# Turning the projection's input rows on VectorE, loaded in quarters, instead of on TensorE

## The chip, the cores and the metric

The kernel runs on one core of one Trainium2 chip, as one launch. The metric is the device time of the launch in microseconds (us). Its engines are TensorE (PE, with its weight loads as PEld), VectorE (DVE), ScalarE (ACT), GpSimd (POOL) and SyncE (SP); SP issues nearly all of the DMAs of the stage in question. All data is 32-bit float.

## The reference, cut to what matters

One layer of a decoder trunk: RMSNorm, one input projection (1024 to 2380 columns), sparse attention beside an SSD scan, an output projection, and a mixture of experts. The change touches only the first two lines of this:

```python
def rmsnorm(x, w):
    xf = x.astype(jnp.float32)
    y = xf * lax.rsqrt(jnp.mean(xf * xf, axis=-1, keepdims=True) + EPS)
    return (y * w.astype(jnp.float32)).astype(x.dtype)

def project(xn, w_in):
    points = np.cumsum(SPLIT_SIZES)[:-1].tolist()
    return jnp.split(xn @ w_in, points, axis=-1)
# q, k, v, indexer q / k / weights, z, x/B/C (then a causal conv of width 4 and SiLU), dt
# indexer: top 256 keys of each query by relu(q_idx . k_idx) * w_idx, for 2048 prompt rows
# bias: rel_bias[rel_bucket(distance)], one column of 383 distances for each of 8 heads
```

x_prompt is 2048 rows of 1024, x_sample 32 rows.

## The kernel before, in words

The launch is a row of stages, each a block with its own semaphores; a stage starts when the one before it has ended on all engines. The first large stage is `project` (profile lines 204 to 870).

*Tiles and loops.* The 2048 rows go in four groups g of 512 (`GW`), each of four tiles s of 128. `x` holds a group's rows, `xT` the same turned (128 partitions of the contraction dimension, 8 blocks k), `w` all of w_in (8 blocks k, 9.75 MB), loaded once by 24 DMAs: 8 for columns 0 to 511 (`w_q`), 8 for 512 to 1091 (`w_a`), 8 for 1092 to 2379 (`w_b`). There is one `x` and one `xT`, so a group's turned rows can be written only when the products of the group before have read them.

*One group.* Fourteen chunks m of 128 output columns (`chunk`, L779, columns by rows, written to the PSUM banks `cm[0]` and `cm[1]` in turn), then four times the row products of a tile (`token_major`: L800 into `rw`, L805 into `zp`). ACT empties each chunk (`evac`, L677); the first four (m 0 to 3) go through the two buffers `stage` to DRAM as `qT`, so `evac` of m = 2 waits for the DMA of m = 0 (`st_out`). A chunk u may start on TensorE once chunk u-2 has been emptied. The last six chunks feed a causal convolution, even ones on DVE, odd ones on POOL (L408 to L418), then a SiLU on ACT (L682). DVE empties the row products (`row_out`, L477 to L481), ACT the z part (`z_copy`, L688).

*The search beside it.* While group g is projected, the index scores of group g-1 are made (L793, L697, L500), and a binary search over their bits finds the 256th largest: `steps` of DVE and ACT in turn (L504, L529 and L703), given out over chunks and row tiles by the tables `BESIDE` and `ROWS` (group 2: 4, 4 and 3 steps behind its first three row tiles; group 3: 2 behind each). `masks` on DVE ends a group's search; for group 1's keys it runs at the start of group 3, and SP stores them (L334) before it issues what follows.

*Norm and turn.* At the end of a group ACT squares and sums each row of the next one (`squares`, L653, 128x1024 each), DVE makes the mean (L446), POOL the power -1/2 (L398) and the product with it (L401). Then TensorE turns each tile in 8 transposes through `tp` (L760), and DVE takes them out, times norm1_w (L452). Only then does the next group's first chunk start. The 32 sample rows go the same way behind group 3, then 112 products (L861), copies, turns and a small convolution (L613 to L640).

*Start.* SP issues four x loads, the parameters, then w. TensorE makes 8 bias products (L812) for `skew`, two before and six behind the first turns, each emptied by DVE (L575) before the next but one.

The order on each engine is the order of the code; nothing is planned at run time. SP's DMAs stand in one queue (q1). Two later stages hold forms that the change brings into this one: L2333 loads a block of w_out through a view `(q k j) f -> k q j f` with q = 4, and L2632 and L2637 load rows in quarters that L2785 and L2793 turn on DVE.

## Time and profile before

| | us |
|---|---|
| median of 3 runs | 3433.72 (3431.33 to 3434.21) |
| the profiled execution, its own time | 3425.01 |
| its span | 3423.2 |
| TensorE busy | 2802.8 (82%) |
| DVE busy | 1616.9 (47%) |
| ACT busy | 1040.9 (30%) |
| POOL busy | 814.5 (24%) |

The span runs from the first to the last instruction of the profiled execution. `project` ends near 789 us of it. A busy share is an average over all stages; what one stage waits for is read from its own stretch. In the rows "L779" is line 779 of the kernel; "xN" counts instructions, and a 32-bit product of TensorE stands as two records.

### The profile page before, as it was taken

The numbers are of one execution on the slowest core, as the hardware profiler recorded it, in microseconds if no ns is written. First come the engines' busy times: TensorE is split into PE (matmuls) and PEld (weight loads), VectorE is DVE, ScalarE is ACT, GpSimd is POOL, SyncE is SP. The second block draws the span as 40 slices with busy tenths as digits, with TensorE's granted clock in tenths as the row PEclk, the third lists the DMA queues.
The fourth block names the chain that finished last, engine by engine and source line by source line (L and its number), as shares of the span: only waits on it lengthen the run. The fifth ranks groups of instructions, "written<-read, shape, count | busy, mean of one in ns | idle before, by whom it ended". The sixth has DMA issues, their size and how long they took to land. (4 is left out here: it accounts for less than half of the span.)

```text
span 3423.2 us, 43104 instructions
## 1 busy us (share of the span) xinstructions
PE 2802.8 (82%) x14178; PEld 1368.1 (40%) x14179; DVE 1616.9 (47%) x3740; ACT 1040.9 (30%) x1887; POOL 814.5 (24%) x940
## 2 busy tenths in 40 slices
PE   7999997987955766786785678997899999999970
PEld 3545454353532334554554444444233333333320
DVE  1136477786856678887663333445111111111117
ACT  1123263563334569874453220010000000000002
POOL 1404031123540323223223220000211111111125
PEclk9999998988867868898998779998999999999995
DMA  5010101012341101100003645641788677886758
GB/s 204 29 47 29 55 20 54 10 36 73 107 127 47 45 29 33 36 29 13 13 11 107 207 144 155 206 156 66 261 292 301 229 252 278 308 295 237 265 187 337
DMA packets 239488, 456.08 MB, mean 133 GB/s; under 512 B 39212, under 2 KB 92958, under 8 KB 239342
## 3 DMA queue, kind: packets, MB, share of 16 engines
q1 hardware_dynamic: 195838, 334.50, 28.3%
q0 software_dynamic: 27872, 89.48, 8.4%
q10 hardware_dynamic: 15632, 30.29, 2.3%
q8 instruction: 75, 1.23, 0.2%
q14 instruction: 71, 0.58, 0.1%
HBM read 368.53 MB, written 85.65 MB: 133 GB/s over the span
## 5 line engine op out<-in xcount | busy, mean ns | idle before, releaser
L779 PE MATMUL pj_cm<-pj_xT,pj_w 128*64 128x512 f32 (+1 forms) x1216 | 395.9, 601 | 5.8 <-ACT pj_xst L677 3.2
L3039 DVE TENSOR_TENSOR ex_hid<-ex_sg,ex_pgu 128x256 f32<-128x256 f32 x83 | 34.9, 421 | 587.1 <-ACT ex_sg L2999 587.1
L3068 PE MATMUL ex_pgu<-pre_down_wgu,ex_xT 128*64 128x512 f32 x1312 | 293.4, 600 | 13.7 <-DVE ex_xT L3035 13.7
L3068 PE MATMUL ex_pgu<-ex_wgu,ex_xT 128*64 128x512 f32 x1344 | 297.7, 595 | 0.7 <-issue 0.7
L2221 PE MATMUL ap_SB<-keep_kT,ap_qs 64*128 64x512 f32 (+3 forms) x640 | 172.6, 633 | 107.6 <-DVE ap_m L2153 79.3
L779 PEld LDWEIGHTS pj_cm<-pj_xT,pj_w 128*64 128x64 f32 (+1 forms) x1216 | 153.5, 163 | 240.6 <-issue 230.7
L2232 PE MATMUL ap_TB<-keep_const,ap_L 128*128 128x128 f32 x1088 | 175.9, 305 | 71.2 <-ACT ap_PT L2014 48.5
L2002 ACT ACTIVATE ap_L<-ap_L,ap_nm 128x128 f32<-128x128 f32 (+15 forms) x128 | 153.2, 1197 | 198.0 <-DVE ap_nm L2158 187.4
L2232 PEld LDWEIGHTS ap_TB<-keep_const,ap_L 128*128 128x128 f32 x1088 | 129.4, 153 | 151.7 <-ACT ap_L L2002 63.0
L2991 POOL DMA_INDIRECT ex_xg<-xn,ex_cur x168 | 161.0, 959 | 104.2 <-issue 104.2
L703 ACT ACTIVATE se_U<-se_sc,se_cand 128x512 bf16<-128x512 f32 (+4 forms) x141 | 162.1, 1151 | 60.3 <-DVEq L525 60.2
L2014 ACT ACTIVATE ap_PT<-ap_TB 128x512 f32<-128x512 f32 (+3 forms) x320 | 155.6, 529 | 73.0 <-PE ap_TB L2232 71.8
L504 DVE TENSOR_SCALAR_CACHE_REDUCE se_U<-se_sc,se_cand 128x384 bf16<-128x384 f32 (+7 forms) x162 | 165.0, 1050 | 12.6
L2241 PE MATMUL ap_OB<-ap_PT,keep_V 128*64 128x128 f32 x2176 | 153.1, 301 | 20.8 <-ACT ap_PT L2014 20.8
L3003 ACT ACTIVATE ex_hT<-ex_ph 128x256 f32<-128x256 f32 x83 | 31.8, 383 | 441.3 <-issue 440.3
L3068 PEld LDWEIGHTS ex_pgu<-pre_down_wgu,ex_xT 128*64 128x64 f32 x1312 | 91.2, 138 | 186.7 <-issue 172.7
L3068 PEld LDWEIGHTS ex_pgu<-ex_wgu,ex_xT 128*64 128x64 f32 x1344 | 92.9, 137 | 175.7 <-issue 175.7
L2988 POOL COPY ex_cur<-pre_rows 128x2 int32 x84 | 15.4, 183 | 618.8 <-DVE ex_xT L3035 618.6
L2241 PEld LDWEIGHTS ap_OB<-ap_PT,keep_V 128*64 128x64 f32 x2176 | 136.2, 153 | 61.2 <-ACT ap_PT L2014 40.9
L2999 ACT ACTIVATE ex_sg<-ex_pgu 128x256 f32<-128x256 f32 x83 | 31.8, 383 | 404.2 <-PE ex_pgu L3068 404.2
L3084 PE MATMUL ex_py<-ex_wd,ex_hT 128*64 128x512 f32 x672 | 151.4, 592 | 2.3 <-ACT ex_hT L3003 2.3
L3084 PE MATMUL ex_py<-pre_down_wd,ex_hT 128*64 128x512 f32 x656 | 147.7, 592 | 0.0
(552 smaller groups left out, 4649.8 us busy)
## 6 DMA issues: line engine op xcount, KB each, us to landing
pre_down_wgu<-in_w_gate SPq DMA_DIRECT2D x16, 2048.0 KB
pre_down_wgu<-in_w_up SPq DMA_DIRECT2D x16, 2048.0 KB
pre_down_wd<-in_w_down SPq DMA_DIRECT2D x16, 2048.0 KB, 9.4
ex_wgu<-in_w_gate SPq DMA_DIRECT2D x16, 2048.0 KB
ex_wgu<-in_w_up SPq DMA_DIRECT2D x16, 2048.0 KB
ex_wd<-in_w_down SPq DMA_DIRECT2D x16, 2048.0 KB
yslot<-ex_y ACTq DMA_DIRECT2D x166, 128.0 KB, 6.4
pj_x<-in_x_prompt SPq DMA_DIRECT2D x16, 512.0 KB, 5.3
```

Of the source, the lines that this page charges most:

```text
L504: v.tensor_scalar(hits[s][:, 0:keys(h, s)], row_of(h, s), cand[:, s:s + 1].bitcast(F32), None, op, ALU.add, accum_out=cnt[:, s:s + 1])
L703: act_e.activation(hits[s][:, 0:keys(h, s)], row_of(h, s), ACT.Sign, bias=cand[:, s:s + 1].bitcast(F32), scale=-1.0, accum_out=cnt[:, s:s ...
L779: mm = pe.matmul(cm[u % 2][cols * n:cols * n + cols, 0:width_], w[:, k, c0:c0 + cols], xT[:, k, 0:width_], start=(k == 0), stop=(k == KD - 1))
L2002: s_.activation(L[:, u % 2, e, 0:n], L[:, u % 2, e, 0:n], ACT.Exp, bias=nm[:, h:h + 1], accum_out=rs[:, i % 2, h:h + 1]).then_inc(exp_ok, 1)
L2014: s_.activation(PT[:, e, o:o + w], TB[t % 2][:, 0:w], ACT.Copy).then_inc(pt_ok, 1)
L2221: pe.matmul(SB[:, 2 * (use % 2) + e, 0:w], qs[hs, i % 2, c, :], keep["kT"][hs, o:o + w], start=True, stop=True).then_inc(s_ok, 1)
L2232: mm = pe.transpose(TB[t % 2][:, j:j + P], L[:, u % 2, e, o + j:o + j + P], ident)
L2241: mm = pe.matmul(OB[HD * e:HD * e + HD, P * c:P * c + P], keep["V"][:, kb, HD * e:HD * e + HD], PT[:, e, P * kb:P * kb + P], start=(kb == ...
L2991: pool.indirect_dma_start(xg[:, hh, :], None, quarters, bass.IndirectOffsetOnAxis(ap=cur[:, hh:hh + 1], axis=0)).then_inc(sm["xg_in"], 16)
L3039: v.tensor_tensor(hid[:], sg[:], pgu[:, DE // 2:DE], ALU.mult).then_inc(sm["hid_ok"], 1)
L3068: mm = pe.matmul(pgu[BR * t:BR * t + BR, :], xT[:, k, :, :], wgu[par][:, k, :, 256 * t:256 * t + 256], start=(k == 0), stop=(k == KD - 1))
L3084: mm = pe.matmul(py[BR * t:BR * t + BR, :], hT[:, k % 2, k // 2, :], wd[par][:, k, 512 * t:512 * t + 512], start=(k == 0), stop=(k == 3))
```

## The change: what it does

1. Rows are loaded in quarters: partition 32q+i of `x` holds, of rows i, 32+i, 64+i and 96+i, columns 256q to 256q+255. That is four DMAs for each tile instead of one. `norm1_w` is loaded the same way, spread to 32 partitions by each of four DMAs.
2. One DVE transpose (in 32x32 blocks) then gives the tile of `xT`; block k of `xT` now holds columns 256q+32k+j on partition 32q+j, so the rows of w_in are loaded in that order, through a view with q = 4 outermost. TensorE's transposes and DVE's L452 go.
3. Squares: ACT sums four quarter rows of each tile (16 operations for a group instead of 4), now behind chunk 4 of the group before. A 0/1 product on TensorE (`same_row`, at chunk 8) adds the four partitions of a row; DVE makes the mean at chunk 9.
4. POOL multiplies by rstd and by norm1_w in two operations for each tile, ahead of its last convolution of the group. For group 0 DVE does both in one operation for each quarter.
5. DVE turns tile s-1 of the next group behind `row_out` of tile s, and the last one behind that; the sample rows behind tile 2 of group 3.
6. Six of the eight bias products stand between the first three chunks of group 0; the skew stores stand behind the four qT stores.

```diff
 @block.sync
+            def load_rows(s, src):
+                groups = src.shape[0] // 32
+                for q in range(4):
+                    sp.dma_start(x[32 * q:32 * q + 32, s, 0:256 * groups].rearrange("p (h c) -> p h c", h=groups),
+                                 src[:, 256 * q:256 * q + 256].rearrange("(h i) c -> i h c", i=32)).then_inc(x_in[s], 16)
             for s in range(GROUP):
-                sp.dma_start(x[:, s, :], xp[0, s * P:(s + 1) * P, :]).then_inc(x_in[s], 16)
+                load_rows(s, xp[0, s * P:(s + 1) * P, :])
-            sp.dma_start(n1[:], io["norm1_w"][0].rearrange("(k p) -> p k", p=P), ...).then_inc(par_in, 16)
+            for q in range(4):
+                sp.dma_start(n1[32 * q:32 * q + 32, :], io["norm1_w"][0:1, 256 * q:256 * q + 256].to_broadcast([32, D // 4])).then_inc(par_in, 16)
+            w_rows = io["w_in"][0].rearrange("(q k j) c -> k q j c", q=4, j=32)
             for k in range(KD):
-                sp.dma_start(w[:, k, 0:512], io["w_in"][0, k * P:(k + 1) * P, 0:512]).then_inc(w_q, 16)
+                sp.dma_start(w[:, k, 0:512], w_rows[k][:, :, 0:512]).then_inc(w_q, 16)
...
-                sp.dma_start(w[:, k, 512:Z0], io["w_in"][0, k * P:(k + 1) * P, 512:Z0]).then_inc(w_a, 16)
+                sp.dma_start(w[:, k, 512:Z0], w_rows[k][:, :, 512:Z0]).then_inc(w_a, 16)
...
-                sp.dma_start(w[:, k, Z0:IN_DIM], io["w_in"][0, k * P:(k + 1) * P, Z0:IN_DIM]).then_inc(w_b, 16)
+                sp.dma_start(w[:, k, Z0:IN_DIM], w_rows[k][:, :, Z0:IN_DIM]).then_inc(w_b, 16)
...
+                if g == 0:
+                    sp.wait_ge(vec_cp, HEADS)
+                    for h in range(HEADS):
+                        sp.dma_start(io["skew"][h]..., vec[:, h, :]).then_inc(skew_w, 16)
 @block.gpsimd
+            def normalise(g, subs, groups):
+                powers(g, 4 * (subs - 1) + groups)
+                each = [P, groups, D // 4]
                 for s in range(subs):
-                    pool.tensor_scalar(x[0:parts, s, :], x[0:parts, s, :], rstd[0:parts, s:s + 1], None, ALU.mult).then_inc(normed, 1)
+                    here = x[:, s, 0:256 * groups].rearrange("p (h c) -> p h c", h=groups)
+                    pool.tensor_tensor(here, here, bc(rstd[:, 4 * s:4 * s + groups].unsqueeze(2), each), ALU.mult)
+                    pool.drain()
+                    pool.tensor_tensor(here, here, bc(n1[:].unsqueeze(1), each), ALU.mult).then_inc(normed, 1)
...
                 for m in range(1, CT, 2):
+                    if m == CT - 1:
+                        normalise(g + 1, GROUP if g + 1 < NG else 1, 4 if g + 1 < NG else 1)
                     conv(g, m)
 @block.vector
+            def turn(g, s, groups):
+                if g:
+                    v.wait_ge(normed, 1 + (g - 1) * GROUP + s + 1)
+                    v.wait_ge(z_done, (g - 1) * GROUP + s + 1)
+                v.transpose(xT[:, :, s * P:s * P + 32 * groups].rearrange("p k (h i) -> p h k i", i=32),
+                            x[:, s, 0:256 * groups].rearrange("p (h k j) -> p h k j", h=groups, j=32)).then_inc(turned, 1)
...
+            for s in range(GROUP):
+                for h in range(4):
+                    here = x[:, s, 256 * h:256 * h + 256]
+                    v.scalar_tensor_tensor(here, here, rstd[:, 4 * s + h:4 * s + h + 1], n1[:], ALU.mult, ALU.mult)
+                v.drain()
+                turn(0, s, 4)
...
                 for s in range(GROUP):
                     row_out(g * GROUP + s, s, P)
+                    if s and g + 1 < NG:
+                        turn(g + 1, s - 1, 4)
+                    if s == 2 and g + 1 == NG:
+                        turn(NG, 0, 1)
                     if g:
                         steps(h, *steps_rows(g, s))
+                if g + 1 < NG:
+                    turn(g + 1, GROUP - 1, 4)
 @block.scalar
+            def squares(g, subs, groups):
...
+                    act_e.wait_ge(x_in[s], 64 * g + 64)
+                    for h in range(groups):
+                        part = slice(256 * h, 256 * h + 256)
+                        act_e.activation(junk[:, part], x[:, s, part], ACT.Square, accum_out=ssq[:, 4 * s + h:4 * s + h + 1]).then_inc(sq, 1)
...
+                    if m == 4:
+                        squares(g + 1, GROUP if g + 1 < NG else 1, 4 if g + 1 < NG else 1)
 @block.tensor
+            def sums(g, cols):
+                pe.wait_ge(sq, 4 * GROUP * g + cols)
+                if g:
+                    pe.wait_ge(mean, g)
+                pe.matmul(tp[0][:, 0:cols], keep["same_row"], ssq[:, 0:cols], start=True, stop=True).then_inc(summed, 1)
...
             for g in range(NG):
-                if g:
-                    for s in range(GROUP):
-                        turn(g * GROUP + s, s, P)
-                pe.wait_ge(xt_ready, (g + 1) * (2 * GROUP) + FREE)
+                pe.wait_ge(turned, (g + 1) * GROUP)
...
+                    if g == 0 and m < 3:
+                        bias_rows(2 * m + 2)
```

## Rows read from the trace of the kernel before

**Rows 1.** The page's first lines: span, and busy time by engine
```profile
span 3423.2 us, 43104 instructions
PE 2802.8 (82%) x14178; PEld 1368.1 (40%) x14179; DVE 1616.9 (47%) x3740; ACT 1040.9 (30%) x1887; POOL 814.5 (24%) x940
```
**Rows 2.** Timeline, start of group 0: start, us, engine, line
```profile
5.70 1.76 SPq L313 DMA_DIRECT2D pj_x<-in_x_prompt  x4
9.17 4.64 SPq L318 DMA_DIRECT2D pj_w<-in_w_in  x8
38.87 36.72 PE L779 MATMUL pj_cm<-pj_xT,pj_w 128*64 128x512 f32 x143
```
**Rows 3.** Timeline: ACT's first two emptied chunks of group 0, and the qT stores of SP
```profile
48.41 0.60 ACT L677 ACTIVATE pj_stage<-pj_cm 128x512 f32<-128x512 f32 x1 [33.97 <-PE pj_cm L779]
49.03 20.92 SPq L351 DMA_DIRECT2D qT<-pj_stage  x4
55.27 0.60 ACT L677 ACTIVATE pj_stage<-pj_cm 128x512 f32<-128x512 f32 x1 [6.27 <-PE pj_cm L779]
```
**Rows 4.** Timeline of TensorE between groups 0 and 1, and 1 and 2
```profile
188.33 7.11 PE L805 MATMUL pj_zp<-pj_w,pj_xT 128*128 128x512 f32 x16
201.77 3.65 PE L779 MATMUL pj_cm<-pj_xT,pj_w 128*64 128x512 f32 x16 [0.85 <-DVE pj_xT L452]
334.91 7.19 PE L800 MATMUL pj_rw<-pj_w,pj_xT 128*128 128x256 f32 x48 [2.73 <-DVE keep_dtr L481]
```
**Rows 5.** Stretches: us; PE, PEld, DVE, ACT, POOL busy; PEclk, DMA share, GB/s
```profile
14.00:20.00 6.00, 3.68 (x8) 1.95 (x9) 0.92 (x3) 0.44 (x2) 4.72 (x3) 1.00 1.05 393
24.00:28.00 4.00, 2.30 (x11) 1.89 (x11) 2.07 (x3) 0.00 (x0) 3.62 (x2) 1.00 0.89 94
2028.00:2032.00 4.00, 3.68 (x18) 3.12 (x17) 2.19 (x3) 2.54 (x6) 0.00 (x0) 0.50 0.26 93
```
**Rows 6.** DMAs by line: L2333's four, and the landing of L322's four
```profile
L2333 SPq DMA_DIRECT2D pre_wo<-in_w_out x4: 529/546/602, 1951.3 to 2021.9; - x4
L322 SPq DMA_DIRECT2D pj_cw<-in_conv_w x4: 447/2144/2525, 18.0 to 23.2; - x4
DMA to landing us min/median/max: 4.0/7.1/8.1
```
**Rows 7.** Groups and lines that stand for the new operations
```profile
L2637 SPq DMA_DIRECT2D mo_xq<-xn x68: 303/432/860, 2088.7 to 2366.7; - x68
L2793 DVE STREAM_TRANSPOSE mo_xnT<-mo_xq 128x1024 f32<-128x1024 f32 x16 | 19.3, 1208 | 0.2
L990 POOL TENSOR_TENSOR sp_tridA<-keep_const,keep_dA 128x1024 f32<-128x1024 f32 x17 | 35.4, 2083 | 56.9 <-PE sp_seg L1196 45.4 <-DVEq L1102 11.5
L500 DVE SCALAR_TENSOR_TENSOR se_sc<-se_U,keep_widx,se_sc 128x256 f32<-128x256 f32 x12 | 5.8, 485 | 4.8 <-ACT se_U L697 3.9
L697 ACT ACTIVATE se_U<-pj_rw 128x256 f32<-128x256 f32 x6 | 2.0, 396 | 0.0
L812 PE MATMUL pj_zp<-keep_const,se_sc 32*128 32x384 f32 x16 | 10.9, 860 | 16.3 <-DVE se_sc L440 15.1 <-DVE se_U L575 1.2
```
**Rows 8.** Timeline, end of group 2, and SP at the start of group 3
```profile
486.48 0.19 POOL L408 COPY pj_xst<-pj_halo 128x3 f32<-128x3 f32 x1
505.59 0.63 ACT L682 ACTIVATE pj_act<-pj_act 128x512 f32<-128x512 f32 x1 [1.12 <-POOL pj_act L418]
512.22 1.04 ACT L703 ACTIVATE se_U<-se_sc,se_cand 128x896 bf16<-128x896 f32 x1 [0.58 <-DVEq L525]
557.10 24.25 PE L779 MATMUL pj_cm<-pj_xT,pj_w 128*64 128x512 f32 x112 [0.87 <-DVE pj_xT L452]
591.00 6.38 SPq L351 DMA_DIRECT2D qT<-pj_stage  x4
```
**Rows 9.** Timeline of DVE, end of the stage
```profile
776.86 0.22 DVE L532 SCALAR_TENSOR_TENSOR se_ub<-se_took,se_bits_i,se_ub 128x4 int32<-128x4 int32 x1
782.17 0.28 DVE L616 COPY keep_V<-pj_rw 32x128 f32<-32x128 f32 x1 [2.02 <-PE pj_rw L861]
```

More of the change, by code:

```diff
@@ L421, in conv @@
                 ins.then_inc(conved_p, 1)
-            normalise(0, P, GROUP)
+            powers(0, 4 * GROUP)
+            pool.wait_ge(par_in, 16 * 6)
             pool.wait_ge(bits_in, 16 * 6)
@@ L440, in _, with means @@
             v.tensor_copy(rbb, bc(rb[:].unsqueeze(2), [BUCKETS, HEADS, P])).then_inc(rb_ok, 1)
[L441 removed]
             v.sem_inc(rw_free, FREE)
[L444 to L454 removed]
+            def means(g, cols):
+                v.wait_ge(summed, g + 1)
+                v.tensor_scalar(ms[:, 0:cols], tp[0][:, 0:cols], 1.0 / D, EPS, ALU.mult, ALU.add).then_inc(mean, 1)
+            def turn(g, s, groups):
[4 more added lines that the diff above has]
+                            x[:, s, 0:256 * groups].rearrange("p (h k j) -> p h k j", h=groups, j=32)).then_inc(turned, 1)
             def conv(g, m):
@@ L590, in _ @@
                         steps(h, *steps_beside(g, m))
+                    if m == 9:
+                        means(g + 1, 4 * GROUP if g + 1 < NG else 1)
                     if m in (9, 11, 13):
@@ L605, in _ @@
             v.tensor_copy(xdec[:, :, :, 0:3], cm[1][:, 0:CT * 3 * DEC_B].rearrange("p (m b j) -> p m b j", m=CT, j=3)).then_inc(st_copied, 1)
-            means(NG, DEC, NG * GROUP + 1)
             last = sum(BESIDE[NG - 1]) + sum(ROWS[NG - 1])
-            steps(NG - 2, last, last + 2)
-            turned_out(NG, DEC, 1)
-            steps(NG - 2, last + 2, last + 4)
+            steps(NG - 2, last, last + 4)
             n = NG * GROUP
@@ L705, in steps @@
                     act_e.drain().then_inc(acnt_ok, 1)
-            squares(0, P, GROUP)
+            squares(0, GROUP, 4)
             for g in range(NG):
@@ L726, in _ @@
                 silu(g, CT - 1)
-                if g + 1 < NG:
-                    squares(g + 1, P, GROUP)
                 for s in range(GROUP):
@@ L732, in _ @@
                         steps(h, *steps_rows(g, s))
-            squares(NG, DEC, 1)
             last = sum(BESIDE[NG - 1]) + sum(ROWS[NG - 1])
@@ L753, in _, with bias_rows @@
             ident = keep["ident"]
-            def turn(n, s, parts):
-                pe.wait_ge(normed, n + 2)
-                for hf in range(2):
-                    pe.wait_ge(xt_ready, 2 * n + hf + 1)
-                    for k in range(4):
-                        mm = pe.transpose(tp[hf][:, k * P:k * P + parts], x[0:parts, s, (4 * hf + k) * P:(4 * hf + k + 1) * P],
-                                          ident[0:parts, 0:parts])
-                    mm.then_inc(turned, 1)
+            def sums(g, cols):
[3 more added lines that the diff above has]
+                pe.matmul(tp[0][:, 0:cols], keep["same_row"], ssq[:, 0:cols], start=True, stop=True).then_inc(summed, 1)
+            def bias_rows(h):
+                if h >= 2:
+                    pe.wait_ge(vec_cp, h - 1)
+                pe.matmul(zp[h % 2][:, 0:384], rbb[:, h, :], keep["bucket_prompt"][0:BUCKETS, :], start=True, stop=True).then_inc(vec_ok, 1)
             def chan_cols(m):
@@ L806, in token_major @@
                 mm.then_inc(z_done, 1)
+            sums(0, 4 * GROUP)
             pe.wait_ge(rb_ok, 1)
-            for h in range(HEADS):
-                if h >= 2:
-                    pe.wait_ge(vec_cp, h - 1)
-                pe.matmul(zp[h % 2][:, 0:384], rbb[:, h, :], keep["bucket_prompt"][0:BUCKETS, :], start=True, stop=True).then_inc(vec_ok, 1)
-                if h == 1:
-                    for s in range(GROUP):
-                        turn(s, s, P)
+            bias_rows(0)
+            bias_rows(1)
             for g in range(NG):
-                if g:
-                    for s in range(GROUP):
-                        turn(g * GROUP + s, s, P)
-                pe.wait_ge(xt_ready, (g + 1) * (2 * GROUP) + FREE)
+                pe.wait_ge(turned, (g + 1) * GROUP)
                 if g:
@@ L831, in _ @@
                     blocks = blocks_beside(g, m)
+                    if m == 8:
+                        sums(g + 1, 4 * GROUP if g + 1 < NG else 1)
                     chunk(g, CHUNKS[m], GW, 0, KD // 2)
+                    if g == 0 and m < 3:
+                        bias_rows(2 * m + 2)
                     for s, kc in blocks[0:1]:
@@ L835, in _ @@
                     chunk(g, CHUNKS[m], GW, KD // 2, KD)
+                    if g == 0 and m < 3:
+                        bias_rows(2 * m + 3)
                     for s, kc in blocks[1:]:
@@ L851, in _ @@
             mm.then_inc(st_turned, 1)
-            turn(n, 0, DEC)
-            pe.wait_ge(xt_ready, 2 * n + 2 + FREE)
+            pe.wait_ge(turned, n + 1)
             pe.wait_ge(rw_free, FREE + n)
```

57 lines of the change are left out of this document (17 added, 40 removed).

## The prediction

> **What bounds the kernel now.** I read the page first [rows 1]: TensorE is busy 82% of the span, the rest far less. `project` ends near 789 us, and everything that the change touches lies in it, so I went through its timeline by engine. In group 0 TensorE begins at 38.87 [rows 2] and then runs without a gap: the first chunk is emptied at 48.41, the next at 55.27, 6.86 us later [rows 3], and the row products run up to the turns. Groups 1 and 2 are bound by TensorE too, with DVE's row copies behind the masks the only wait (2.73 us at 334.91) [rows 4]. At the end of group 2 the search of DVE and ACT is behind TensorE, and from there DVE sets the end: the turns, then the masks, then SP's stores, then qT [rows 8]. At the end of the stage the last search steps end at 777.08 and the last copies of the sample rows begin at 782.17, behind products that began late [rows 9]. So the TensorE time saved counts in groups 0 and 1, DVE and ACT time in group 2, and the queue of SP wherever something waits for a landing.
>
> **The change, part by part.**
>
> *Loading w, the term that decides.* The 24 loads of w now read through a view whose outermost dimension is 4 (q). The trace holds this form: L2333, four loads of w_out, 512 KB each [rows 6]. Behind the last of them, issued at 2021.9, when nothing else moves, the DMA share is 0.26 and the rate 93 GB/s, where the loads of w at 14 to 20 us, with 128 outermost, have a share of 1.05 and 393 GB/s [rows 5]. A share of 0.26 of 16 engines is 4 engines: one load of this form runs on four, at a quarter of 393, 98 GB/s. The trace has no two such loads in flight at once, so whether the next load takes other engines is not seen; I take the same four, since each of the four moved alike and nothing in the rows speaks of a rotation.
>
> The Trainium skill ("DMA: Bandwidth & Descriptors", "Why a DMA increments its semaphore by 16 and not by 1") says that a DMA uses the largest number of engines up to 16 that divides the outermost dimensions of both sides, and that on SP's queue these are the lowest-numbered ones. By that rule 4 and 128 give 4, with which the share of 0.26 agrees [rows 5], and all 24 loads share one set of four; that second half no row shows.
>
> Timing. x now takes 16 issues of 0.43 us, the median of the same form [rows 7], from 5.70 [rows 2], so to 12.6; six small parameter loads make it 15.4 for the first load of w. I let its bytes start at 17. w_q is 1024 rows x 512 x 4 B = 2.10 MB: 21.3 us, landed at 38.3. w_a (580 columns, 2.38 MB) 24.2 us: 62.5. The conv_w loads are made of 4-byte pieces: in their stretch (24 to 28) the rate fell to 94 GB/s at a share of 0.89 [rows 5]; about 4 us: 66.5. w_b (1288 columns, 5.28 MB) 53.8 us: 120.3.
>
> *What waits for it.* DVE is ready before w_q: last x landed about 15, ACT's sixteen squares of 128x256 at 0.396 [rows 7] plus reading the sums end about 17.5, sums, mean and power (about 1 us) 20.5, then 16 products of DVE at up to 0.485 and 4 turns of 1.21 [rows 7], 12.6 us: about 33, bounded by 35. So group 0 starts at 38.3 on w_q, as before on the bias products (38.87). Six bias products move in between the chunks, 0.65 us each by their pairs of records (group mean 0.86 of overlapping records) [rows 7]; they lie before chunk 4, whose start is set otherwise.
>
> SP's queue is worked off in order. The sign: conv_w, 3 KB a load, needed a median of 7.1 us to land while w was ahead of it [rows 6]. Behind w_b now stand the x loads of group 1 (2.10 MB at 393, 5.3 us: 125.6) and then qT(0) and qT(1), landed about 126.5. ACT cannot empty chunk 2 into `stage` before qT(0) has landed, and chunk 4 cannot start before chunk 2 is emptied: 127.2. Before, chunk 4 started at 55.27 + 2 x 6.86 = 69.0 [rows 3]. That is +58.2. TensorE has then idled for over 50 us; the first chunk behind an idle took 48.4 - 38.87 = 9.5 us against 6.86 [rows 2, 3], +2.6. **Group 0: +60.8.** w_a (62.5) and w_b (120.3) are both in before they are needed then.
>
> *Turns between groups 0 and 1.* From the end of the last z product (188.33 + 6.95 = 195.28) to the next chunk at 201.77 are 6.5 us of 32 transposes and L452 [rows 4]. What is late next is the last tile: its DVE turn waits for that product, 1.21 [rows 7] and two semaphores, 1.5. **-5.0.** POOL's work on the rows is in time: 1 us and 8 operations of 2.08 (L990, same shape) [rows 7], 17.7 us, ahead of its last convolution, against over 55 us of row products. It delays that convolution by 17 us; in group 0 nothing but the SiLU and z_copy stands behind it, with 20 us to spare.
>
> *Between groups 1 and 2.* The same 5.0. Squares on ACT behind chunk 4 (6.5 us) are made up by chunk 9, since ACT has 1.3 us to spare a chunk. But POOL's 17.7 us now run beside DVE's masks, and what is behind the masks is the wait of 2.73 at 334.91 [rows 4]. DVE operations with two inputs beside POOL are stretched in places; I charge 2.4, bounds 0 and 4.5. **-2.6.** The Trainium skill ("SBUF — State Buffer", "Who interferes with whom") has a lock between a GpSimd operation that reads SBUF and a DVE operation with two SBUF inputs. By that the charge would be most of the upper bound; no row separates it here.
>
> *Between groups 2 and 3.* ACT loses 1.4 by the squares at chunk 4 that it has not made up by chunk 9, and DVE gains the wait for squares that stood behind the last convolution. But POOL starts on the rows at 486.5 + 1.6 [rows 8], takes 17.7 plus 0.5, and its last convolution (10.7 us) ends at 517 instead of 505.5. The SiLU behind it (505.59 before) is ahead of z_copy and of the search steps on ACT: the first step is at 518.3 instead of 512.22, +6.1 [rows 8]. Two turns inside the chain add 2.4, the POOL work that no longer runs beside the steps returns 1.5; the end then has two turns of 1.21 instead of 7.2 us of turns with TensorE. Chunk 0 of group 3 at 558.7 instead of 557.10: **+1.6**; with 2.6 us for each POOL operation it would be +5, without any delay by POOL -5.
>
> *Start of group 3.* Four loads instead of one for the sample rows stand ahead of qT(0), issued at 591.00, on which ACT and TensorE wait: three more issues of about 0.4, **+1.2** [rows 7, 8].
>
> *End.* The sample rows are turned already, so their 112 products (13.0 us) lie beside the last four search steps. These are late next: they end at 777.08 less 0.5 for mean and L452. The copies then follow without the wait: 2.7 us of them, so what began at 782.17 begins at 778. **-4.6** [rows 9], bounds -3 and -6.
>
> Sum: 60.8 - 5.0 - 2.6 + 1.6 + 1.2 - 4.6 = +51.4. The profiled execution took 3425.0, 1.8 more than its span; so 3476.4. The median of the runs shown is 3433.7, 8.7 above the profiled one; against it the forecast is **3485 us**.
>
> **Rivals.**
>
> *A: successive narrow loads run on different engines.* Then 24 loads in flight fill all 16 and w arrives as before. For it: nothing in the rows excludes it, as no two were in flight at once. Against: every load of this form seen got four, and nothing shows a choice. Then group 0 starts by DVE at 34 with 3.9 of bias products behind it, against 38.87: -1.0, and the sum is -1.0 - 9.4 = -10.4: 3423. This is the case on the other side; it decides as soon as the mean DMA share between 17 and 40 us is above about 0.7.
>
> *B: four engines, but the stores are not held behind the loads.* Then w_b (120.3) binds, at chunk 8, where 38.3 + 3.9 + 2.6 + 55 = 99.8 would be due. Six chunks and a slow start from 120.8 end at 164.6 instead of 137.6: +27, in all +17.6: 3451. Against: the 7.1 us of conv_w.
>
> *C: four engines at less than a quarter.* 93 GB/s as in the row itself gives w 104.8 us instead of 99.3, +5.5; more if rows of 2 KB cost more than the 4 KB rows of w_out. At 80 GB/s +22: 3507.
>
> *D: the quarters of x or the many operations on ACT, DVE and POOL cost more.* POOL at the upper price in groups 1 and 2 is +7: 3492, inside the range.
>
> **How the numbers follow.** The forecast with D 0.68, A 0.17, B 0.10, C beyond 3505 0.05. The forecast's own range: the rate (93 to 98) +5.5, start of w +-2, POOL +4 and -7, end +-1.5: 3472 to 3500. To hold 8 in 10 it takes in B below and part of C above and leaves out A: 3446 to 3506. The measurement tells 0.2%, 6.9 us, from no change. A is faster in 0.12 and the same in 0.05; all else is slower, 0.83.
>
> **What would show it.** DMA share near 0.25 and about 98 GB/s between 17 and 120 us; TensorE idle some 50 us before chunk 4 of group 0, released by ACT writing `stage`, and this by the DMA of qT; qT's time to land above 60 us. If instead the idle is before chunk 8, it is B; if there is none, A. The gaps between groups should shrink from 6.5 to 1.5 us at the first two, the first search step behind group 2's rows come 6 us later in its group, DVE's turns measure 1.21 and POOL's row operations about 2.1 each. Wrong would be: w landing at full rate, or POOL operations so long that TensorE waits for `turned` in groups 1 and 2 by more than 3 us.

## The result, and the profile after

The changed kernel takes 3504.22 us (median of 8 runs, 3499.11 to 3512.81) where the kernel before took 3431.19 beside it (8 runs, 3426.04 to 3434.59): 1.0214 times as long, 95% interval 1.0202 to 1.0227. The forecast was 3485, with 3446 to 3506 as its range.

The page of the changed kernel, span and busy times (before: [rows 1]):

```profile
span 3503.1 us, 43027 instructions
PE 2794.8 (80%) x14052; PEld 1360.1 (39%) x14053; DVE 1640.6 (47%) x3739; ACT 1049.6 (30%) x1983; POOL 827.5 (24%) x949
```

The span is 79.9 us longer although TensorE works 8 us less. DVE has 24 us more and POOL 13; part of that is operations that take longer than before, as is seen below. (The profiled execution of the kernel before was 6 us faster than its median; by the medians the difference is 73.0 us.)

Its timeline at the start of group 0, SP's queue (an engine name that ends in q marks the issue on a queue, and the duration is what the xN issues took together; a bracket at the end of a row holds the idle time of the engine before it and what ended it; before: [rows 2, 3]):

```profile
5.47 7.46 SPq L318 DMA_DIRECT2D pj_x<-in_x_prompt  x16
15.77 12.95 SPq L329 DMA_DIRECT2D pj_w<-in_w_in  x8
28.76 22.76 SPq L331 DMA_DIRECT2D pj_w<-in_w_in  x8
51.57 12.23 SPq L333 DMA_DIRECT2D pj_cw<-in_conv_w  x4
65.01 25.73 SPq L337 DMA_DIRECT2D pj_w<-in_w_in  x8
90.79 33.03 SPq L318 DMA_DIRECT2D pj_x<-in_x_prompt  x16
123.86 8.81 SPq L358 DMA_DIRECT2D qT<-pj_stage  x4
```

Eight loads of w that took 4.64 us to issue [rows 2] now take 12.95, 22.76 and 25.73: SP itself stands still at the issues. The first store of qT, issued at 49.03 before [rows 3], is issued at 123.86. It lands at most 7.0 us later (2.4 at the median over all stores of the line), so nearly all of the wait is ahead of the issue and not behind it.

TensorE and ACT in that time:

```profile
40.17 5.91 PE L807 MATMUL pj_cm<-pj_xT,pj_w 128*64 128x512 f32 x16 [17.68 <-issue]
130.96 1.20 ACT L704 ACTIVATE pj_stage<-pj_cm 128x512 f32<-128x512 f32 x2 [70.97 <-DMA qT<-pj_stage]
131.70 30.64 PE L807 MATMUL pj_cm<-pj_xT,pj_w 128*128 128x512 f32 x80 [55.66 <-ACT pj_stage L704]
```

The stretches of that time (columns as in [rows 5]):

```profile
20.00:40.00 20.00, 2.50 (x4) 0.73 (x3) 12.23 (x22) 0.00 (x0) 2.91 (x1) 1.00 0.26 99
70.00:90.00 20.00, 6.04 (x30) 1.73 (x26) 0.00 (x0) 0.00 (x0) 0.00 (x0) 0.72 0.25 105
```

TensorE idles 55.66 us for `stage`, and ACT waited for the DMA of qT. The share is 0.25 to 0.26 and the rate 99 to 105 GB/s with many narrow loads in flight: together they keep no more than four engines busy. That takes rival A away.

The rest of `project`, from the timeline of TensorE (before: [rows 4, 8]):

```profile
262.44 3.65 PE L807 MATMUL pj_cm<-pj_xT,pj_w 128*64 128x512 f32 x16 [1.41 <-DVE pj_xT L470]
408.28 9.70 PE L828 MATMUL pj_rw<-pj_w,pj_xT 128*128 128x256 f32 x48 [13.51 <-DVE keep_dtr L498]
440.25 3.65 PE L807 MATMUL pj_cm<-pj_xT,pj_w 128*64 128x512 f32 x16 [1.41 <-DVE pj_xT L470]
635.38 25.87 PE L807 MATMUL pj_cm<-pj_xT,pj_w 128*64 128x512 f32 x112 [12.14 <-DVE pj_xT L470]
859.33 0.31 PE L893 MATMUL pj_zp<-keep_const,pj_x 32*128 32x32 f32 x1 [16.45 <-DVEq L647]
```

The turns between groups leave a gap of 1.41 us where 6.5 were [rows 4], as forecast. But the wait for DVE's row copies in group 1 grew from 2.73 [rows 4] to 13.51, and group 3 begins 78.3 us later than before [rows 8] after group 2 began 70.9 later.

Where the 13.51 come from is seen on DVE, behind the last convolution of group 1, with POOL's row work in the same time:

```profile
369.68 2.93 POOL L409 TENSOR_TENSOR pj_rstd<-pj_ms,pj_half 128x16 f32<-128x16 f32 x1
372.68 2.00 POOL L417 TENSOR_TENSOR pj_x<-pj_x,pj_rstd 128x1024 f32<-128x1024 f32 x1
...
377.40 2.34 POOL L417 TENSOR_TENSOR pj_x<-pj_x,pj_rstd 128x1024 f32<-128x1024 f32 x1
...
384.23 2.35 POOL L419 TENSOR_TENSOR pj_x<-pj_x,pj_n 128x1024 f32<-128x1024 f32 x1
...
388.57 2.35 POOL L419 TENSOR_TENSOR pj_x<-pj_x,pj_n 128x1024 f32<-128x1024 f32 x1
372.19 5.80 DVE L486 SCALAR_TENSOR_TENSOR pj_act<-pj_xst,pj_cw,pj_act 128x512 f32<-128x512 f32 x3
377.91 1.85 DVE L555 TENSOR_TENSOR se_cand<-se_ub,se_xb 128x4 int32<-128x4 int32 x1
379.85 0.75 DVE L521 TENSOR_SCALAR_CACHE_REDUCE se_U<-se_sc,se_cand 128x512 bf16<-128x512 f32 x1
384.40 2.18 DVE L572 TENSOR_TENSOR se_ub<-se_hi,se_lo 128x1 int32<-128x1 int32 x1
```

The same operations in the kernel before, where POOL is in its convolution or idle:

```profile
311.32 2.78 DVE L469 SCALAR_TENSOR_TENSOR pj_act<-pj_xst,pj_cw,pj_act 128x512 f32<-128x512 f32 x3
314.02 0.15 DVE L538 TENSOR_TENSOR se_cand<-se_ub,se_xb 128x4 int32<-128x4 int32 x1
314.27 0.75 DVE L504 TENSOR_SCALAR_CACHE_REDUCE se_U<-se_sc,se_cand 128x512 bf16<-128x512 f32 x1
317.26 0.55 DVE L555 TENSOR_TENSOR se_ub<-se_hi,se_lo 128x1 int32<-128x1 int32 x1
```

An operation on four numbers a partition takes 1.85 us instead of 0.15, one on a single number 2.18 instead of 0.55. Each ends with the row operation of POOL beside it: 377.91 + 1.85 and 377.40 + 2.34 are both near 379.75, 384.40 + 2.18 and 384.23 + 2.35 are both 386.58. The sweep over one tile takes 0.75 in both kernels. From the end of the convolution to the first row copy it is 29.5 us instead of 20.0, and the convolution's three products took 3.0 us more.

The wait has a second price, on TensorE's clock. The granted clock was 1.00 (2.4 GHz) up to 395 us, when TensorE fell idle, and 0.50 (1.2 GHz) from 400 to 412 us. The 48 row products behind the wait took 9.70 us, where they took 7.19 behind the wait of 2.73 in the kernel before [rows 4], in which the granted clock stayed at 1.00: 2.5 us more.

### The profile page after: what moved, and what is told of

Its sections match the earlier page's. It is cut to its first block and busy times, and to the rows that moved or that the text cites. A ratio compares the mean times of both kernels' runs of the same rounds, so it can differ in the third digit from the quotient of the medians.

```text
span 3503.1 us, 43027 instructions
## 1 busy us (share of the span) xinstructions
PE 2794.8 (80%) x14052; PEld 1360.1 (39%) x14053; DVE 1640.6 (47%) x3739; ACT 1049.6 (30%) x1983; POOL 827.5 (24%) x949
## 5 line engine op out<-in xcount | busy, mean ns | idle before, releaser
L807 PE MATMUL pj_cm<-pj_xT,pj_w 128*64 128x512 f32 (+1 forms) x1216 | 405.2, 609 | 95.4 <-ACT pj_stage L704 55.7
L3094 PE MATMUL ex_pgu<-pre_down_wgu,ex_xT 128*64 128x512 f32 x1312 | 293.0, 599 | 13.6 <-DVE ex_xT L3061 13.6
```

What stands on the lines that cost most here:

```text
L807: mm = pe.matmul(cm[u % 2][cols * n:cols * n + cols, 0:width_], w[:, k, c0:c0 + cols], xT[:, k, 0:width_], start=(k == 0), stop=(k == KD - 1))
L3094: mm = pe.matmul(pgu[BR * t:BR * t + BR, :], xT[:, k, :, :], wgu[par][:, k, :, 256 * t:256 * t + 256], start=(k == 0), stop=(k == KD - 1))
```

## The experiments

All times below in the table are starts on TensorE in the profiled execution: chunk 4 of group 0 (c4, read from the start of TensorE's work or the end of the chunk before it), chunk 0 of groups 1, 2 and 3, and the first product of the stage that follows `project`. The ratio is to the kernel before, run beside it on the same chip; "-" was not read. The diffs below are cut to their core: "..." and words in brackets stand for what is left out.

```
kernel             ratio (95%)              c4     group 1  group 2  group 3  next stage
before             1                        69.0   201.77   369.30   557.10   801.39
changed            1.0214 (1.0202-1.0227)   131.7  262.44   440.25   635.38   877.40
old_narrow_w       1.0048 (1.0032-1.0064)   125.2  260.35   427.82   615.68   857.99
qt_on_act          1.0147 (1.0123-1.0171)   76.4   243.55   421.04   615.93   858.01
w_wide             1.0078 (1.0055-1.0100)   80.6   211.43   389.26   584.41   826.54
w_wide_norm_late   1.0074 (1.0051-1.0096)   80.1   210.40   388.72   581.71   821.65
w_by8              1.0061 (1.0042-1.0079)   74.1   201.19   378.85   577.09   818.18
w_by8_norm_first   1.0025 (1.0011-1.0040)   -      203.49   377.90   568.32   809.89
w_by8_half_rows    1.0003 (0.9989-1.0016)   -      201.25   372.03   559.80   800.90
old_norm_early     1.0012 (1.0002-1.0022)   69.0   201.93   376.04   563.88   808.56
fold_pool          0.9994 (0.9983-1.0006)   71.7   198.82   369.32   557.07   797.47
fold_act           0.9971 (0.9960-0.9982)   71.7   198.80   362.56   550.33   790.75
```

**The narrow view of w alone, in the kernel before** (old_narrow_w).

```
+            w_rows = io["w_in"][0].rearrange("(q k j) c -> k q j c", q=4, j=32)
-  sp.dma_start(w[:, k, 0:512], io["w_in"][0, k * P:(k + 1) * P, 0:512])
+  sp.dma_start(w[:, k, 0:512], w_rows[k][:, :, 0:512])        (and so for 512:Z0, Z0:IN_DIM)
```

> The kernel before, with one edit: its 24 loads of w read through the view whose outermost dimension is 4. The rows of w then stand in another order than the columns of x, so the products are of other pairs than in the reference; counts and shapes of all work are unchanged. Theory 1 (the narrow view alone makes the loss of group 0): w at 98 GB/s, qT(0) lands behind w_b and the x loads, chunk 4 of group 0 begins near 127 to 131 instead of 69; 60 us more than before, 3491. Rival (the loss needs the quarter loads of x or the row work of the change too): under 50 us, below 3481.

Chunk 4 of group 0 began at 125.2 instead of 69.0:

```profile
112.57 13.45 SPq L352 DMA_DIRECT2D qT<-pj_stage  x4
125.21 71.55 PE L780 MATMUL pj_cm<-pj_xT,pj_w 128*128 128x512 f32 x176 [55.90 <-ACT pj_stage L678]
```

Groups 1, 2 and 3 began 58.6, 58.5 and 58.6 us later than before, so nothing of it comes back there and the view alone makes the loss of group 0. The whole time can't be used: at 1.0048 it lies where the rival put it, though the next stage still begins 56.6 us late. With other products the stages behind `project` ran on other data and executed fewer instructions (13978 matmuls against 14178 [rows 1]), which is the likely reason. The expectation in whole microseconds overlooked that; the one for `project` holds.

**The stores of qT on another queue** (qt_on_act).

```
-  (SP) sp.dma_start(io["qT"][m][:, t0:t0 + GW], stage[:, m % 2, :])             for g == 0
+  (ACT, behind evac) act_e.wait_ge(cm_free, FREE + u + 1)
+  act_e.dma_start(io["qT"][m][:, 0:GW], dst).then_inc(st_out[m % 2], 16)
-  if g == 0 and m == 8: pe.wait_ge(w_b, 16 * KD)
+  if g == 0 and m == 6: pe.wait_ge(w_b, 16 * KD)
```

> The changed kernel with its narrow loads of w, but the four stores of qT of group 0 are issued by ACT's queue, and TensorE waits for w_b two chunks earlier, where it first reads those columns. Theory 1a (the stores are held only by their place behind w_b and the x loads in SP's queue): they land in about 3 us, chunk 4 begins near 69 to 72, and w_b, landed near 119.6, holds the seventh chunk instead, which began near 146 in the changed kernel: 22 to 26 us less, about 3480. Rival (the four DMA engines that carry w are the bottleneck of the stores too, on whichever queue they are): qT(0) still lands near 120 or later, and the time is within 5 us of the changed kernel, 3500.

Chunk 4 came at 76.4, and then w_b held the seventh chunk:

```profile
59.74 0.60 ACT L706 ACTIVATE pj_stage<-pj_cm 128x512 f32<-128x512 f32 x1 [8.24 <-PE pj_cm L812]
60.37 0.33 ACTq L709 DMA_DIRECT2D qT<-pj_stage  x1
126.73 9.26 PE L812 MATMUL pj_cm<-pj_xT,pj_w 128*128 128x512 f32 x16 [36.26 <-DMA pj_w<-in_w_in]
```

ACT waits for TensorE and never for a store, while the four engines are still full of w. So it was SP's queue, not the engines, that held qT. The gain is 18.9 us at group 1 and 19.4 at the end of `project`, a little under the 22 to 26 expected, because w_b landed later than the 119.6 assumed: by the DMA records of the traces its last piece ended at 122.9 us in the changed kernel and at 125.2 here, so the stores can have cost it 2.3 us at most. This is the prediction's rival B made by hand. B was put 34 us under the forecast, which was too hopeful for two reasons: w_b lands late, and it is needed two chunks earlier than B had it. The seventh chunk already reads columns from 1604 on, which are part of w_b, while both kernels wait for w_b only ahead of the ninth. In both it had landed long before the seventh chunk (at 42.0 us before, at 122.9 against 148 in the changed kernel), there only thanks to the wait for qT; who removes that wait has to move the other one, as this run does.

**w in 12 wide loads** (w_wide).

```
-  for k in range(KD): sp.dma_start(w[:, k, c0:c1], w_rows[k][:, :, c0:c1])
+  for q in range(4):
+      sp.dma_start(w[32 * q:32 * q + 32, :, c0:c1],
+                   io["w_in"][0, 256 * q:256 * q + 256, c0:c1].rearrange("(k j) c -> j k c", j=32))
```

> The changed kernel, but the same bytes of w go by 12 loads of 32 partitions x 8 blocks (outermost dimension 32 on both sides) instead of 24 loads whose outermost dimension is 4. Theory 1 (the loads of w on four engines cost group 0 what the profile shows, some 62 us): w lands at full rate, chunk 4 of group 0 begins near 69 instead of 131.70, and the time is 3504 - 62 = 3442 us, 0.3% above the kernel before. Rival 1 (the quarter loads of x, at 216 GB/s, or ACT and POOL in group 0 hold it back as well): only some 50 us return, 3454. Rival 2 (theory 1 is right, but what is late behind it eats the gain): group 0 gains 62, the later stages lose part of it. If the remainder is DVE and POOL in groups 1 and 2, chunk 0 of group 2 is then about 8 us earlier than before and chunk 0 of group 3 about 16 us later than that sets out, at before + 14 to + 17.

50.9 us came back inside `project`, not 62 (rival 1). Stretches of this kernel (columns as in [rows 5]), and its chunk 4 in the timeline:

```profile
14.00:20.00 6.00, 0.65 (x3) 0.57 (x3) 0.94 (x3) 3.68 (x18) 0.00 (x0) 1.00 1.04 209
20.00:40.00 20.00, 8.00 (x20) 2.51 (x20) 12.29 (x23) 0.00 (x0) 2.92 (x1) 1.00 1.05 192
```

```profile
80.64 30.68 PE L809 MATMUL pj_cm<-pj_xT,pj_w 128*128 128x512 f32 x80 [10.55 <-ACT pj_stage L706]
```

All 16 engines are busy (1.04, 1.05) but move 192 to 209 GB/s, where the loads into 128 partitions moved 393 at the same share and with the same rows of 2 KB [rows 5]. Loads into 32 partitions ran at half the rate here. The Trainium skill ("SBUF — State Buffer", "Door 1: The DMA port swizzle") says that the rate depends on how many of 16 ports the partitions reach, and that 32 neighbouring ones reach half of them; the trace agrees. The quarter loads of x in the changed kernel are of this kind too (216 GB/s at a share of 1.06 between 9 and 14 us). The rest, 9.7 us in group 0, 10.3 in group 1 and 7.3 in group 2, is what the next runs take apart.

**w in another order of rows** (w_by8).

```
-  w_rows = io["w_in"][0].rearrange("(q k j) c -> k q j c", q=4, j=32)
+  w_rows = io["w_in"][0].rearrange("(p k) c -> k p c", k=KD)
-  x[:, s, 0:256 * groups].rearrange("p (h k j) -> p h k j", h=groups, j=32))
+  x[:, s, 0:256 * groups].rearrange("p (h j k) -> p h k j", h=groups, j=32))
```

> The changed kernel with another order of the 1024 columns: slot k of partition p holds row 8p + k of w, so each of the 24 loads of w has 128 as its outermost dimension on both sides, and DVE's turns read x with a stride of 8 elements instead of 1. Theory 1 (what was left in group 0 of the kernel with 12 wide loads was their rate of 200 GB/s, as they write 32 partitions at a time): w lands at some 390 GB/s, qT(0) is not waited for, chunk 4 of group 0 begins near 70 and chunk 0 of group 1 near 201 (before: 201.77). The +10 in group 1 and +7 in group 2 stay: 10 us less than with the wide loads, ratio to before 1.004 to 1.006, about 3447. Rival 1: the quarter loads of x for group 1 and not w hold qT(0), and chunk 4 begins at 75 or later, ratio 1.006 to 1.008. Rival 2: DVE's turn with the stride takes well over 1.24 us, and the start of every group is later by 4 times the difference at group 0 and once at the others.

```profile
37.79 6.26 PE L807 MATMUL pj_cm<-pj_xT,pj_w 128*64 128x512 f32 x16 [15.18 <-DVE pj_xT L470]
24.82 2.01 DVE L470 STREAM_TRANSPOSE pj_xT<-pj_x 128x1024 f32<-128x1024 f32 x1
49.13 25.86 SPq L358 DMA_DIRECT2D qT<-pj_stage  x4
201.19 3.65 PE L807 MATMUL pj_cm<-pj_xT,pj_w 128*64 128x512 f32 x16 [2.18 <-DVE pj_xT L470]
```

Theory 1 holds: no chunk waits for qT, and group 1 begins at 201.19, 0.6 us ahead of before (w moved at 360 GB/s between 24 and 30 us, a little under the 390 expected). Chunk 4 begins at 74.1 and not near 70: the six bias products between the chunks take 0.84 us each. So of the kernel's loss nothing is left in group 0. Rival 2 is true as well and small: the turn with a stride of 8 takes 2.01 us, not 1.24, so group 0 begins 3 us later than with wide loads and each gap is 2.18 instead of 1.41. In groups 1 and 2 the loss is as large as ever: 10.1 us in group 1 (378.85) and 10.4 in group 2 (577.09).

**POOL's row work behind its last convolution** (w_wide_norm_late).

```
                 for m in range(1, CT, 2):
-                    if m == CT - 1:
-                        normalise(g + 1, ...)
                     conv(g, m)
+                normalise(g + 1, ...)
```

> w_wide, and POOL scales the rows of the next group behind the group's last convolution instead of ahead of it. Theory 2a (the delay is in the order on POOL: the last convolution, the SiLU behind it and ACT's steps behind that wait for the row work): 6 to 8 us less than w_wide in group 2, some 3434. Theory 2b (the delay is DVE's two-input operations stretched beside POOL's row operations): the row work still runs beside the masks in group 1 and beside the row copies and steps in groups 1 and 2, so no more than 3 us return, 3439 to 3442. Rival: the turns of DVE now wait for the scaled rows, TensorE begins the next group late, and it is slower than w_wide, 3445 or more.

1.0074 against 1.0078, and TensorE's wait in group 1 is 14.96 instead of 13.52. The stretch moved with POOL's work; these are DVE's masks in this kernel while POOL is on the rows (335.39 to 354.7):

```profile
334.14 0.48 DVE L1794 SCALAR_TENSOR_TENSOR se_U<-se_U,se_need 128x256 f32<-128x256 f32 x1
340.68 2.03 DVE L1794 SCALAR_TENSOR_TENSOR se_U<-se_U,se_need 128x384 f32<-128x384 f32 x1
347.41 2.42 DVE L1790 TENSOR_SCALAR se_U<-se_sc,se_cand 128x512 f32<-128x512 f32 x1
352.74 2.61 DVE L1794 SCALAR_TENSOR_TENSOR se_U<-se_U,se_need 128x512 f32<-128x512 f32 x1
355.42 0.75 DVE L1796 SCALAR_TENSOR_TENSOR se_sc<-se_sc,se_low,se_U 128x512 f32<-128x512 f32 x1
```

The mask operations in this time take 1.8 to 3.0 us each, and the last shown, 0.75, is the first behind POOL's end. So the order on POOL is not the cause in group 1 (theory 2a falls there; 2.2 us of it are seen in group 2, where the search waits for the last SiLU), the meeting of the two engines is. The last convolution of POOL stands here where it stood in the kernel before, so the row operations do this by themselves.

**Half of the row work** (w_by8_half_rows).

```
   pool.tensor_tensor(here, here, bc(rstd...), ALU.mult).then_inc(normed, 1)
-  pool.drain()
-  pool.tensor_tensor(here, here, bc(n1[:].unsqueeze(1), each), ALU.mult)
```

> w_by8 without POOL's product with the norm weights in groups 1 to 4 (weights of 1 give or take 0.02, so the rows are a little off), half of its row operations. Theory 2b: half of the stretch goes, TensorE's wait in the rows of group 1 falls from 13.5 to about 8 and chunk 0 of group 3 begins 7 to 9 us earlier than in w_by8. Rival (the stretch is from the convolutions of POOL, from the 16-column power, or from DMA traffic): less than 3 us.

TensorE's wait in group 1 fell from 15.22 to 8.26 and group 2 began 6.8 us earlier. Group 2 gave another 10.5, so that chunk 0 of group 3 came 17.3 us earlier and not 7 to 9; that DVE and ACT lie on the path there is the likely reason and was not tested. Half the POOL operations took away 17.3 of w_by8's 20.0 us. The cost comes with these operations; a power over 16 columns (2.93 us) was left as it was, and POOL's last convolution was only moved forward by what stood ahead of it.

**The row work where POOL was idle** (w_by8_norm_first).

```
-  if m == CT - 1: normalise(g + 1, ...)        (sums ahead of chunk 8, means 9, squares 4)
+  if m == 1:      normalise(g + 1, ...)        (sums ahead of chunk 5, means 6, squares 3)
```

> w_by8, and the row work of POOL for the next group stands ahead of its first convolution instead of ahead of its last (squares behind chunk 3, sums ahead of chunk 5, means behind chunk 6), where POOL was idle and DVE runs search steps whose sweeps read one tile. Theory 2b (operations of DVE that read two tiles of SBUF wait for POOL's row operations): masks in group 1 take about 20 us again instead of 29.5, TensorE's wait in the rows of group 1 falls from 13.5 to about 3, 9 to 11 us less there and up to 5 in group 2: ratio to w_by8 0.996, ratio to before 0.999 to 1.002. Rival (the search steps are stretched instead, or POOL's convolutions become late): less than 4 us return.

The masks are free again (TensorE's wait for the row copies of group 1 is 0.92 us), but the search steps beside the chunks pay:

```profile
288.74 7.13 PE L807 MATMUL pj_cm<-pj_xT,pj_w 128*128 128x512 f32 x16 [2.04 <-ACT pj_xst L704]
301.30 15.98 PE L807 MATMUL pj_cm<-pj_xT,pj_w 128*128 128x512 f32 x32 [5.42 <-ACT pj_xst L704]
291.68 1.07 DVE L546 TENSOR_TENSOR se_took<-se_cnt,se_lim 128x4 int32<-128x4 f32 x1 [0.17 <-ACTq L732]
```

Each step has a few tiny operations on two tiles, and L546, 0.16 at the median, takes 1.07. Of group 1's 10 us some 3 came back, of group 2's 10 some 8, and 2.3 us were lost in group 0, which was not taken apart. The ratio went from 1.0061 to 1.0025, just outside theory 2b's 0.999 to 1.002: the masks were freed as it says, and the steps were stretched as the rival says. The work found another victim here.

**The same move in the kernel before** (old_norm_early).

```
-  (POOL, behind all convolutions) normalise(g + 1, P, GROUP)
+  (POOL, ahead of the last one)   normalise(g + 1, P, GROUP)
   (ACT squares behind chunk 4, DVE means behind chunk 9)
```

> The kernel before with one part of the change: squares behind chunk 4, means behind chunk 9, and POOL's scaling of the rows (one operation with a column of scales for each tile) ahead of its last convolution. Loads of x and w and the turns by TensorE as before. Theory 2b: 4 POOL operations and a 4-column power, some 8 us instead of 20, stretch DVE's masks and convolution by up to 5 us in group 1: chunk 0 of group 2 begins 2 to 5 us later than before, that of group 3 0 to 6 later, ratio 1.000 to 1.003. Rival (only two-tile operations of POOL do harm; one with one tile and a column does none): TensorE's wait in the rows stays at 2.7, and the time is 0 to 3 us under before.

```profile
310.10 11.58 POOL L401 TENSOR_SCALAR pj_x<-pj_x,pj_rstd 128x1024 f32<-128x1024 f32 x4
314.78 0.15 DVE L537 TENSOR_TENSOR se_cand<-se_ub,se_xb 128x4 int32<-128x4 int32 x1
324.81 1.75 DVE L1762 TENSOR_TENSOR_SCAN se_U<-se_U,se_zero 128x256 f32<-128x256 f32 x1
338.77 10.08 PE L797 MATMUL pj_rw<-pj_w,pj_xT 128*128 128x256 f32 x48 [6.43 <-DVE keep_dtr L480]
```

The move does harm by itself: the wait rose from 2.73 to 6.43, the products behind it took 10.08 us instead of 7.19, as the granted clock was 0.50 from 338 to 344 us, and group 2 began 6.7 us later than before, more than the 5 expected. By the medians it costs 0.12%. But the row operations in this form, one input tile and a column of scales, are not what stretches DVE. In the middle of them its operation on four numbers took 0.15 us, which beside POOL's operations on two tiles took 1.85; and no operation of DVE waited for more than 0.7 us beside them, where each of them takes 2.8. From the start of its last convolution to the first mask DVE took 9.7 us, 9.8 in the kernel before. The masks then took 17.1 us instead of 13.6, beside POOL's last convolution, which the row work had pushed back and which holds operations on two tiles (the scan at 324.81 took 1.75 us, 0.69 before). So the rival was right about the operations and wrong about the wait. In the changed kernel the row operations were not only more (18.2 us against these 11.6) but also of the form that blocks. No run tried one-tile operations with a column of scales on the quarters.

**The norm weights put into w** (fold_pool), and **the rows of groups 1 and 2 scaled by ACT** (fold_act).

```
+  (ACT, group 0)  for sem, c0, c1 in ((w_q, 0, 512), (w_a, 512, Z0)): for k in range(KD):
+      act_e.activation(w[:, k, c0:c1], w[:, k, c0:c1], ACT.Copy, scale=n1[:, k:k + 1])
+  (POOL, group 0) pool.tensor_scalar(w[:, k, Z0:IN_DIM], ..., n1[:, k:k + 1], None, ALU.mult)
-  (POOL, each group) pool.tensor_tensor(here, here, bc(n1[:].unsqueeze(1), each), ALU.mult)
+  fold_act only: (ACT, groups 0 and 1, behind silu(g, CT - 1))
+      act_e.activation(part, part, ACT.Copy, scale=rstd[:, 4 * s + hq:4 * s + hq + 1])
```

> w_by8 with the norm weights multiplied into the rows of w once, in group 0 (ACT for the columns to 1092 between the landing of w and the first chunks, POOL for the rest), so that POOL has one product a tile of rows instead of two in groups 1 to 4 and all products are those of the reference. Theory 2b: times as in the kernel that left the weights out (chunk 0 of group 2 at 372.0, of group 3 at 559.8), ratio to before 0.999 to 1.002. Rival: the scaling of w holds the first chunks, chunk 0 of group 0 later than 38.5 or chunk 4 later than 75, and the ratio is above 1.002.

> fold_pool, and the rows of groups 1 and 2 are scaled by ACT (16 operations of 128x256 behind the group's last SiLU), where it has no search steps; POOL does it for group 3 and the sample rows alone. Theory 2b: with no POOL row work beside the masks of group 1 TensorE's wait there falls from 8.3 to under 3, chunk 0 of group 2 at 365 to 367, group 3 as in fold_pool, 5 to 7 us less than fold_pool, ratio to before 0.997 to 0.999. Rival (ACT's 6.4 us ahead of the copies of z hold TensorE by the two buffers of z): TensorE waits as long for z_free, and it is no faster than fold_pool.

Both came out as expected, with every start some 2.5 us earlier still, as group 0 begins at 35.8 instead of 37.8 (DVE's products there have one factor less) and the ratio of fold_pool is 0.9994; fold_act:

```profile
29.61 5.46 ACT L741 ACTIVATE pj_w<-pj_w,pj_n 128x580 f32<-128x580 f32 x8 [1.56 <-DMA pj_w<-in_w_in]
321.26 6.48 ACT L768 ACTIVATE pj_x<-pj_x,pj_rstd 128x256 f32<-128x256 f32 x16
332.33 7.19 PE L842 MATMUL pj_rw<-pj_w,pj_xT 128*128 128x256 f32 x48 [2.90 <-DVE keep_dtr L500]
```

The scaling of w lies beside DVE's preparation of group 0 and holds nothing. With ACT on the rows TensorE's wait is 2.90 again (8.21 in fold_pool), and 6.8 us less at group 2 stay to the end. fold_act takes 3426.87 us, 0.9971 of before (0.9960 to 0.9982): the idea of the change, turns on DVE instead of TensorE, together with its other parts and these repairs, gains 0.3% once w is loaded wide and POOL is kept from DVE's masks of group 1. It beats both kernels. The turns were not measured alone.

## Why the prediction was right, and where a term was off

The mechanism of the large term was right, and the sum came out 21.6 us too small: 51.4 us forecast, 73.0 measured by the medians. Inside `project` it stands so (us later than before):

```
                     forecast   measured
start of group 1       +55.8      +60.7
start of group 2       +53.2      +70.9
start of group 3       +54.8      +78.3
next stage             +51.4      +76.0
```

That 3504.22 lies in the range is partly luck. The forecast's own range ended at 3500; the last six us were added for slower loads (rival C), and what used them up was POOL.

- **Group 0, +60.8; measured +65.7 at the end of the last z product** (261.03 against 195.28). Chunk 4 was put at 127.2 and came at 131.7 (+62.7 instead of +58.2), and what follows the idle time, with the granted clock at 0.50 until 136 us, cost 3.0 instead of 2.6. The mechanism is as told: four engines, qT behind w_b and the x loads in SP's queue, ACT waiting for `stage`. By the DMA records of the trace w_b's last piece landed at 122.9 and not at 120.3: the x loads of group 1 did not wait for its end but moved beside it from 104 us on (share 0.36, 125 GB/s between 100 and 110), and its own rate fell from 104 to about 91 GB/s. The x loads ended at 129.7, 6.8 us behind w_b, where 5.3 had been put at 393 GB/s: quarters move at about half of that (207 GB/s at a share of 0.94 between 120 and 125 us). One sign was wrong: a landing above 60 us for qT. SP stands at the issue of loads, and the store's own landing took 7 us.
- **Turns between groups 0 and 1, -5.0.** The gap is 1.41 instead of 6.5: -5.1.
- **Between groups 1 and 2, -2.6; measured +10.3** (from +60.7 to +70.9). The step that failed: the price of POOL's row work beside DVE's masks. This term was mis-sized, and with the next it makes 18.6 of the 24.6 us by which the forecast for the end of `project` was too small. The prediction charged 2.4 us, with 4.5 as its upper bound; it cost 12.7 by the end of the masks. Of these 3.0 are on the convolution ahead and 9.5 on the masks: 6.9 while the row operations run and 2.6 behind them, beside POOL's last convolution, which they had pushed back. Another 2.7 us come behind the wait, nearly all from the granted clock of 0.50, a term that the prediction did not have here: 12.7 + 2.7 - 5.1 is the 10.3. The prediction shows no row for its bound; in the kernel before such stretches are seen only beside POOL's convolutions, whose two-tile operations on 512 columns take 1.3 us. The row operations are twice as wide, take 1.96 and 2.39 us at the mean and stand in a row, so a DVE operation of the harmed kinds waits for up to a whole one. The section that the prediction set beside this term, the Trainium skill ("SBUF — State Buffer", "Who interferes with whom"), speaks of an exclusive lock, under which one engine fully blocks for the whole instruction of the other. The trace agrees for POOL's operations on two tiles: the 2.18 us end with POOL's operation. It does not for every GpSimd operation that reads SBUF: beside those with one tile and a column of scales DVE was held for 0.7 us at most out of 2.8 (old_norm_early).
- **Between groups 2 and 3, +1.6; measured +7.3.** POOL began its row work 2.0 us later in the group than put, and it took 20.4 us with the power (2.93 us where 1 had been put: 16 columns instead of 4) instead of 18.2. The first search step behind the rows began at 593.90, 10.7 us later in its group than before instead of 6.1.
- **Start of group 3, +1.2, and end, -4.6; measured -2.6 together** from group 3's chunk 0 to 859.33, against -3.4.
- **Squares behind chunk 4, bias products between the chunks, the extra operations on ACT:** hidden, as forecast.

Rival A is refuted by the share of 0.25 with many loads in flight; B by the 55.66 us on `stage`, and its mechanism is shown where the stores are moved; C is not seen while only w is loaded (99 to 105 GB/s); D was what happened, at 18.6 us over the forecast in groups 1 and 2 where it was priced at 7. What is left open: the spans differ by 3.9 us more than the 76.0 at the end of `project`, behind which nothing was changed, and the medians by 3.0 less. The executions of one kernel differ by more than that (3426.04 to 3434.59 before), and no run looked for it.

## What to carry to other kernels

Before an access pattern is changed to suit an engine, count the outermost dimension of every DMA that it touches and the partitions that one load writes: here 4 meant a quarter of the rate and 32 partitions half, and what stood behind in the queue paid too. Work for POOL is not free because POOL is idle: look at what DVE runs at the same time. If POOL's operation reads two tiles, charge the rest of it for each DVE operation on two tiles that meets it; with one tile and a column of scales it was far less in these traces. Add the slower products behind a long wait of TensorE. Ask whether a factor can be folded into a weight that stays, or be left to ACT, before looking for another time slot.

## What the runs showed of the hardware beyond that

- A queue that is full of narrow loads holds its engine at the issue: one load of w took 2.9 us at the median and up to 6.1 to issue, where eight wide ones took 4.64 together [rows 2].
- Stores of 128 partitions issued from ACT's queue landed while four engines were full with SP's loads, without a wait on ACT; the loads ended 2.3 us later.
- Loads behind a narrow one in the same queue are not held until it ends: with w_b still on four engines, the x loads of group 1 moved from 104 us on.
- A turn of 128x1024 by DVE takes 1.24 us from unit stride and 2.01 from a stride of 8 elements.
- DVE operations on one tile with per-partition scalars (TENSOR_SCALAR of the masks, 0.49 to 2.42 us) were blocked by POOL's operations on two tiles as well as DVE's own two-tile operations; the sweep with an accumulated count never was (0.75 us throughout).
- In the rows of group 1, the 48 products behind a wait of TensorE of 6.43 to 15.22 us took 8.6 to 10.1 us, at a granted clock of 0.50 at first in the three kernels looked at; behind waits of 2.73 and 2.90 us they took 7.19.
